# The gate projection of a recurrence phase: three reduced-precision products per block of weights, or one plain float32 product

### What is the reference?

```python
proj = rms_norm(h, norm_gain) @ w_in          # rows x 1024 @ 1024 x IN_COLS
att, rcols, g_r = split_projection(proj)      # g_r: the 512 gate columns of the recurrence heads
q, k, v, g_a = attn_qkv(att, ...)             # g_a: the 512 gate columns of the attention heads
o_a = chunk_band_attention(q, k, v, table)
o_r, S = rwkv_branch(rcols, prev, state, g_r, ...)   # ends in  y * silu(g_r)
z = concatenate([o_a * silu(g_a), o_r])
h = h + z @ w_out
```

### What does the change do?

The gate weights (2 x 8 x 512 words per partition) and the activations are loaded straight into the place from which TensorE reads them, as plain float32. The splits on ScalarE, VectorE and GpSimd and their semaphores go. Each `k` is one plain float32 matmul: 8 per half, 16 per tile, in ten blocks of one or two by the new `GATE_BLOCKS` (one key, 19.6, became 21.7). The first four weight blocks are loaded when the projection's last products have been made, the other four in the recurrence's second round; TensorE waits for all four blocks of a half before its first product.

```diff
-        self.gate_w = [self.place("gate_w_" + n, [P, 2, KT, AW], AT_X + i * KT * D, F32R) for i, n in enumerate(("hi", "lo"))]
+        self.gate_w = self.place("gate_w", [P, 2, KT, AW], AT_X)
+        self.last_gate_x = self.place("last_gate_x", [P, KT, P], AT_GATE_X)
...
-        FIRST_GATES = ([(0, 10), (1, 17), (2, 30), (3, 31), (4, 33), (5, 34)],
-                       [(6, 12), (7, 13), (8, 22), (9, 26.1), (10, 27), (11, 28.5)])
-        GATE_BLOCKS = (((1.1, 5), (3.2, 5), (5.2, 5), (7.3, 5), (9.3, 4)), ((13.4, 4), (17.5, 4), (19.6, 4), (23.6, 4), (28.9, 8)))
-        FIRST_SPLITS = (4, 5), (6, 7)
-        GATE_W_AT = ((13, 14), (14, 15), (15, 18), (18.5, 23.5))
+        FIRST_GATES = ([(0, 10), (1, 17), (2, 30), (3, 33)], [(4, 13), (5, 22), (6, 26.1), (7, 28.5)])
+        GATE_BLOCKS = (((1.1, 2), (3.2, 1), (5.2, 2), (7.3, 1), (9.3, 2)), ((13.4, 2), (17.5, 2), (21.7, 1), (23.6, 2), (28.9, 1)))
...
             def load_gate_w(i):
-                sp.dma_start(x_raw[i % 2][:].rearrange("p k n -> p (k n)"), io["w_gate"][i]).then_inc(gate_w_loaded[i % 2], 16)
+                j, ks = gate_blocks[i]
+                sp.dma_start(gate_w[:, j, ks, :].rearrange("p k n -> p (k n)"), io["w_gate"][i]).then_inc(gate_w_loaded[j], 16)
...
-            def split_x(t):
-
-                wait(pool, gate_written, 2 * t)
-                for i in range(2):
-                    ks = slice(4 * i, 4 * i + 4)
-                    pool.wait_ge(x_hi_ready, 2 * t + i + 1)
-                    nc.gpsimd.tensor_tensor(x_lo[:, ks, :], x_raw[t % 2][:, ks, :], x_hi[:, ks, :].bitcast(F32), ALU.subtract).then_inc(x_lo_ready, 1)
...
-                for i in range(2):
-                    ks = slice(4 * i, 4 * i + 4)
-                    nc.scalar.activation(x_hi[:, ks, :], x_raw[t % 2][:, ks, :], ACT.Copy).then_inc(x_hi_ready, 1)
...
                 for i in range(first, first + n):
-                    k, m = divmod(i, 2) if i < 2 * KT else (i - 2 * KT, 2)
                     if i == 0:
                         wait(pe, gate_copied, 2 * t + j)
-                    if m == 0 and k % 4 == 0:
-                        pe.wait_ge(x_hi_ready, 2 * t + k // 4 + 1)
-                    if m == 2 and k % 4 == 0:
-                        pe.wait_ge(x_lo_ready, 2 * t + k // 4 + 1)
-                    if t == 0 and m == 0 and k % 2 == 0:
-                        pe.wait_ge(w_lo_ready, 4 * j + k // 2 + 1)
-                    x, w = ((x_hi, w_hi), (x_hi, w_lo), (x_lo, w_hi))[m]
-                    mm = nc.tensor.matmul(ps_gate[:], x[:, k, :], w[:, j, k, :], start=i == 0, stop=i == 3 * KT - 1)
-                    if j == 1 and i == 2 * KT - 1:
-                        mm.then_inc(x_hi_read, 1)
-                if first + n == 3 * KT:
+                        if j == 0:
+                            pe.wait_ge(gate_x_loaded[t % 2], 16 * (t // 2 + 1))
+                        if t == 0:
+                            pe.wait_ge(gate_w_loaded[j], 16 * KT // 2)
+                    mm = nc.tensor.matmul(ps_gate[:], gate_x(t)[:, i, :], gate_w[:, j, i, :], start=i == 0, stop=i == KT - 1)
+                if first + n == KT:
                     mm.then_inc(gate_written, 1)
```

More of the change, by code:

```diff
@@ L124, in __init__ @@
         self.gate_w_loaded, self.gate_x_loaded = [[sem(f"{n}{i}") for i in range(2)] for n in ("gate_w_loaded", "gate_x_loaded")]
-        self.gate_w_hi, self.gate_w_lo = sem("gate_w_hi"), sem("gate_w_lo")
-        self.gate_x_hi, self.gate_x_lo = sem("gate_x_hi"), sem("gate_x_lo")
         self.out_w_loaded, self.out_w_hi, self.out_w_lo = [sem(f"out_w_loaded{i}") for i in range(4)], sem("out_w_hi"), sem("out_w_lo")
@@ L878, in rwkv_projection_phase @@
         x_hi, x_lo = ([shared.shift_x_first[m], at(f"x_{n}1", [P, KT, GT, P], AT_X + 2 * m * GT * D, F32R)] for m, n in enumerate(("hi", "lo")))
-        (gate_hi, gate_lo), (gate_x_hi, gate_x_lo) = shared.gate_w, shared.gate_x
+        gate_w = shared.gate_w
         xs_first, r_consts, r_params = shared.xs, shared.consts, shared.params
@@ L920, in done @@
             return (first_unit[g + 1] + 1 - j) // 2
-        GATE_AT = (0, 4, 7, 9)
         def splits(g, m):
@@ L960, in load_gate_w @@
             def load_gate_w(i):
-                wait(sp, shared.gate_w_lo, i)
-                sp.dma_start(w_raw[0][:].rearrange("p k n -> p (k n)"), io["w_gate"][i]).then_inc(shared.gate_w_loaded[i % 2], 16)
+                sp.dma_start(gate_w[:, 0, 2 * i:2 * i + 2, :].rearrange("p k n -> p (k n)"), io["w_gate"][i]).then_inc(shared.gate_w_loaded[0], 16)
             def load_xs(t):
@@ L1005, in _ @@
                     if g == GROUPS and c == 0:
-                        load_gate_w(1)
+                        for i in range(2):
+                            sp.wait_ge(projected[i], done(GROUPS - 1, i))
+                        for i in range(2):
+                            load_gate_w(i)
                     if g == GROUPS and c == 1:
@@ L1023, in _ @@
                         store_v(DEC)
-                        load_gate_w(4)
-                        sp.wait_ge(shared.gate_x_lo, 2)
-                        sp.dma_start(w_raw[1][:].rearrange("p k n -> p (k n)"), io["w_gate"][5]).then_inc(shared.gate_w_loaded[1], 16)
                         sp.wait_ge(v_raw_stored, 16 * (DEC + 1))
@@ L1038, in _ @@
                     if g == 1:
-                        load_gate_w(0)
-                        sp.dma_start(w_raw[1][:], io["xT"][0]).then_inc(shared.gate_x_loaded[0], 16)
+                        sp.dma_start(w_raw[0][:], io["xT"][0]).then_inc(shared.gate_x_loaded[0], 16)
                     if g == GROUPS - 1:
@@ L1086, in store @@
                     act.dma_start(io["xs_T"][c, :, first(g) * P:(first(g) + n) * P], out[q % 2][:, 0:n * P]).then_inc(stored[q % 2], 16)
[L1088 to L1098, removed]
             for k in range(4, KT):
@@ L1140, in _ @@
                             split_x(g + 1, k)
[L1141 to L1144, removed]
             for j in range(2):
@@ L1160, in split_x @@
                                         ALU.subtract).then_inc(x_lo_ready, 1)
[L1162 to L1169, removed]
             for k in range(4, KT):
@@ L1193, in _ @@
                             split_x(g + 1, k)
[L1194 to L1197, removed]
         @block.tensor
@@ L1297, in rwkv_phase @@
         states = at("states", [P, PAIRS, NS, HD], AT_GATE_X + 2 * D)
-        (w_hi, w_lo), (x_hi, x_lo), x_raw = shared.gate_w, shared.gate_x, shared.raw
+        gate_w, (x_hi, x_lo), x_raw = shared.gate_w, shared.gate_x, shared.raw
         (out_hi, out_lo), z_gate, z_att, z = shared.out_w, shared.z_gate, shared.z_att, shared.z
@@ L1394, in rwkv_phase @@
         gate_w_loaded, gate_x_loaded, gate_written, gate_copied = shared.gate_w_loaded, shared.gate_x_loaded, sem("gate_written"), sem("gate_copied")
-        gate_stored, w_hi_ready, w_lo_ready, x_hi_ready, x_lo_ready = sems2("gate_stored"), shared.gate_w_hi, shared.gate_w_lo, shared.gate_x_hi, shared.gate_x_lo
+        gate_stored = sems2("gate_stored")
         set_up, run_ready, head_sums_ready = sem("set_up"), sem("run_ready"), sem("head_sums_ready")
@@ L1406, in rwkv_phase @@
         w_written, w_ready, q_written, z_ready, y_ready = sem("w_written"), sem("w_ready"), sem("q_written"), sem("z_ready"), sem("y_ready")
-        y_crossed, x_hi_read = sem("y_crossed"), sem("x_hi_read")
+        y_crossed = sem("y_crossed")
         rhs_written, rhs_ready, u_written, u_ready = sem("rhs_written"), sem("rhs_ready"), sem("u_written"), sem("u_ready")
@@ L1483, in rwkv_phase, with gate_x @@
         gate_blocks = [(j, slice(k, k + 2)) for j in range(2) for k in range(0, KT, 2)]
-        def gate_block(ap):
-            return ap.rearrange("p k n -> p (k n)").rearrange("p (k n) -> p k n", k=2)
+        def gate_x(t):
+            return shared.last_gate_x if t == DEC else x_raw[t % 2]
         XS_STORES = [shift_stores(j, len(SHIFT_UNITS)) for j in range(2)]
@@ L1553, in load_gate_w @@
             def load_gate_w(i):
-                sp.dma_start(x_raw[i % 2][:].rearrange("p k n -> p (k n)"), io["w_gate"][i]).then_inc(gate_w_loaded[i % 2], 16)
+                j, ks = gate_blocks[i]
+                sp.dma_start(gate_w[:, j, ks, :].rearrange("p k n -> p (k n)"), io["w_gate"][i]).then_inc(gate_w_loaded[j], 16)
             def load_gate_x(t):
-                sp.dma_start(x_raw[t % 2][:], io["xT"][t]).then_inc(gate_x_loaded[t % 2], 16)
-            last_w = len(gate_blocks) - 1
+                sp.dma_start(gate_x(t)[:], io["xT"][t]).then_inc(gate_x_loaded[t % 2], 16)
             for j in range(2):
                 sp.wait_ge(shared.xs_stored[j], 16 * XS_STORES[j])
[L1562 to L1565, removed]
             def store_gates(t, j):
@@ L1572, in first_gates @@
                     yield 12.1
+                    for i in range(4, len(gate_blocks)):
+                        load_gate_w(i)
                     store_gates(0, 0)
```

(17 more changed lines are left out.)

### Where does the old version spend its time?

How to read it: one execution, slowest core, us unless ns; L and a number is a source line. 1 busy time by engine, 2 the same in 40 slices (tenths; PEclk the granted TensorE clock), 3 DMA queues, 4 the chain that set the end, 5 groups by cost and what they waited for, 6 DMA issues and landing times. The chain is left out here.

```text
span 1647.2 us, 46699 instructions
## 1 busy us (share of the span) xinstructions
PE 1586.8 (96%) x20178; PEld 1295.4 (79%) x20178; DVE 804.6 (49%) x1152; ACT 879.3 (53%) x1833; POOL 502.3 (30%) x355
## 2 busy tenths in 40 slices
PE   6999999999999899999988999999999998999999
PEld 5788888888888788899986877777877776777787
DVE  4344544454444530111236677677677678533432
ACT  6565666666655531122247677777677676223320
POOL 2523221222120012221223456456456456400000
PEclk9999999999999999999999999999999999999999
DMA  6322211122113543433353223223223225286652
GB/s 243 95 75 93 73 48 60 56 73 60 60 43 121 202 128 116 137 102 114 109 182 125 62 77 102 68 77 102 68 77 101 69 95 200 81 305 222 210 175 77
DMA packets 136301, 184.43 MB, mean 112 GB/s; under 512 B 59153, under 2 KB 88337, under 8 KB 135842
## 3 DMA queue, kind: packets, MB, share of 16 engines
q1 hardware_dynamic: 129186, 170.83, 32.3%
q10 hardware_dynamic: 6912, 10.62, 1.8%
HBM read 122.42 MB, written 59.55 MB: 110 GB/s over the span
## 5 line engine op out<-in xcount | busy, mean ns | idle before, releaser
L681 PE MATMUL a_ps_proj<-a_w_hi,a_x_hi 128*128 128x512 f32 x384 | 156.4, 407 | 0.0
L681 PE MATMUL a_ps_proj<-a_w_hi,a_x_lo 128*128 128x512 f32 x384 | 150.6, 392 | 0.0
L681 PE MATMUL a_ps_proj<-a_w_lo,a_x_hi 128*128 128x512 f32 x384 | 150.1, 391 | 0.0
L589 DVE SCALAR_TENSOR_TENSOR a_stage<-a_ps_s,a_new_bias 128x256 f32<-128x256 f32 x64 | 27.2, 425 | 237.9 <-PE a_ps_s L708 237.9
L2519 PE MATMUL r_ps_gate<-gate_w_hi,gate_x_hi 128*128 128x512 f32 x272 | 119.3, 439 | 4.7 <-PEq L66 3.5
L1185 DVE SCALAR_TENSOR_TENSOR j_out<-j_ps,j_rest,j_part 128x512 f32<-128x512 f32 (+2 forms) x45 | 29.0, 644 | 170.4 <-ACT j_last_cols L1129 129.8
L2519 PE MATMUL r_ps_gate<-gate_w_lo,gate_x_hi 128*128 128x512 f32 x272 | 111.9, 411 | 0.0
L362 POOL TENSOR_TENSOR a_xT<-a_xT,a_row 128x1024 f32<-128x1024 f32 x17 | 40.5, 2380 | 228.1 <-DMA a_row<-scratch_rstd 222.1
L473 ACT ACTIVATE a_stage<-a_stage,a_small 128x640 f32<-128x640 f32 (+4 forms) x128 | 95.8, 751 | 1.2 <-DVE a_small L597 1.2
L1059 POOL TENSOR_TENSOR j_v_prev<-j_v_prev,shift_x 128x512 f32<-128x512 f32 x17 | 22.3, 1313 | 229.5 <-DMA j_v_prev<-scratch_v_raw 217.5
L708 PEld LDWEIGHTS a_ps_s<-a_kT,a_qT 64*128 64x128 f32 x592 | 60.0, 186 | 33.1 <-issue 28.0
(11 more groups left out here) (412 smaller groups left out, 4674.1 us busy)
## 6 DMA issues: line engine op xcount, KB each, us to landing
a_xT<-in_x_T SPq DMA_DIRECT2D x17, 512.0 KB, 3.3
scratch_xT<-a_xT SPq DMA_DIRECT2D x17, 512.0 KB, 2.6
raw<-scratch_xT SPq DMA_DIRECT2D x17, 512.0 KB, 5.4
scratch_gates<-r_gate_out SPq DMA_DIRECT2D x34, 256.0 KB, 2.9
z_gate<-scratch_gates SPq DMA_DIRECT2D x17, 512.0 KB, 4.0
a_x<-in_x_prompt SPq DMA_DIRECT2D x16, 512.0 KB, 3.5
o_x<-in_x_prompt SPq DMA_DIRECT2D x14, 512.0 KB, 5.0
out_y_prompt<-o_y SPq DMA_DIRECT2D x14, 512.0 KB, 2.9
```

The costliest lines, as they stand in the source:

```text
L589: nc.vector.scalar_tensor_tensor(out=out[:, :, OLD:WIN], in0=ps_new, scalar=SCALE, in1=new_bias[:, 2 * c:2 * c + 2, :], op0=ALU.mult, op1= ...
L681: mm = nc.tensor.matmul(ps_proj[:], a[n % 2][:, k, :], w[:, k, g * AW:(g + 1) * AW], start=(k == 0 and i == 0), stop=(k == KT - 1 and i == 2))
```

### What were the times without the change?

| | before |
|---|---|
| median of the timed runs | 1645.35 us |
| the profiled execution's own time | 1649.03 us |
| its span in the trace | 1647.2 us |
| TensorE busy | 1586.8 us, 96% |
| VectorE / ScalarE / GpSimd busy | 804.6 / 879.3 / 502.3 us |
| mean granted TensorE clock | 0.992 |
| all waits of TensorE that the trace lists from 800 to 1380 us, summed | 20.8 us |
| gate matmuls (all on L2519) | 3 groups of 272 |

### What was expected?

TensorE was taken to bound the recurrence phase. The sum was 1645 + 50 (plain products) - 5 (waits lost at the phase's start) + 4 (new waits) = about 1694 us, range 1680 to 1709 us.

### Faster or slower?

Change in run time: +4.0%.

The changed kernel takes 1714.31 us (median of 5 executions, 1706.74 to 1716.82) against 1646.21 us for the kernel before (5 executions, 1644.6 to 1649.35): 68 us more, a ratio of 1.0399 with a 95% interval of 1.0373 to 1.0426. The forecast was 1694 us, so slower as foretold, but 20 us more than its middle and above its range. The profiled execution is the fastest of the five, 1706.74 us with a span of 1705.0 us, 57.8 us longer than the span before. The mean granted TensorE clock of the five is higher for the two fastest and lower for the three slowest, among which it does not order the times: 0.991 (1706.74 us), 0.990 (1710.7), 0.984 (1714.31), 0.986 (1715.9), 0.986 (1716.82).

What follows compares the result with a forecast made beforehand.

Steps and rivals of the forecast that it cites:

- TensorE bounds the phase, so the products' time counts in full: Recurrence phase, 800 to 1380 us: TensorE waits only 20.8 us, so plain products add 0.18 us per k, 50 us.
- Entering and leaving a block cost the same, about 0.2 us: Gate blocks in each tile: still ten blocks, so entering and leaving, about 0.2 us a block, cost the same.
- The start of the phase gives back about 5 us, by waits that go: Start of the recurrence phase: with nothing to split, a few of its waits go, about 5 us back.
- "0 to 10 us" of new waits, put in the sum as 4: Chain behind shorter gate blocks, eight products to one at 28.9: waits of some tenths, 0 to 10 us over all tiles.
- "The splits that go were off the path": Removed copies and subtractions on ScalarE and GpSimd: shorter queues, can give back no more than the 20.8 us of waits.
- The rival, that a full product costs only 0.62 us per k: Gate products: 616 ns records are half-row products; shorter by 0.07 us per k, 19 us, to about 1625 us; chance 0.06.

### Why the prediction missed

The main cause of the 68 us is in two parts. The larger is TensorE's own time: for each block of 128 input channels (a k) a plain float32 product of 512 columns is two records 0.429 us apart, 0.858 us, where three float32r products take 0.697 us. The kernel with three gate products instead of one at the tile's end, so that TensorE no longer waits there, still took 36.7 us more than the kernel before (1687.15 against 1650.45 us; the changed kernel itself took 1717.27 us beside them). The second is a wait at each tile's end, most of it by a collision of GpSimd and VectorE: with GpSimd's multiplication held back until VectorE's masking product was done, and nothing else altered, the changed kernel took 1690.9 us instead of 1717.27 us, 26 us less.

- **TensorE bounds the phase, so the products' time counts in full: right, and the term too large.** The forecast took 0.18 us more per k and 50 us in all. Measured by the start distances it is 0.16 us and 44 us; with the waits at tile ends gone the kernel was 36.7 us slower. Too large by 6 to 13 us, which hid a part of the waits that the forecast missed. The estimate read a record's length less an assumed tail (0.435 us) and took 0.69 us for the three; the distances say 0.858 and 0.697 us. In the profile of the kernel without these waits the phase began 3 us earlier than before (861.3 against 864.5 us); the rest of the 44 - 36.7 us is not resolved.
- **Entering and leaving a block cost the same, about 0.2 us: right,** 1.91 us for two products and 1.06 us for one.
- **The start of the phase gives back about 5 us, by waits that go: not shown.** The first head-sum product, early in the phase, began 4.1 us earlier in the first profile of the change (860.4 against 864.5 us), but only 0.4 us earlier in the second (864.1 us). One difference is the clock: from 857 to 859 us it was granted at 1.00 in the first of them, and at 0.50 in the second and in the kernel before. How much of the 4 us is clock is open.
- **"0 to 10 us" of new waits, put in the sum as 4: this step failed.** There were 28.3 us of them, 1.75 us at each tile's end. The forecast saw that the gate block at the tile's end, behind which GpSimd, VectorE and ScalarE prepare the next level, fell from eight products to one, 1.95 to 1.06 us. That is 0.9 us a tile, or 14 us for 16 tiles, if the chain behind has no slack; it was not followed to VectorE and ScalarE to see whether there was any. There was hardly any, about 0.2 us: with GpSimd held, 0.7 us a tile were still waited for.
- **"The splits that go were off the path", and their removal can only give back: this step failed too, and weighs most.** They were off the path, but GpSimd's subtraction waited for the gate products, and so kept GpSimd still while VectorE's product on the path ran. Without it GpSimd's next multiplication starts 0.07 us ahead of that product, which then takes 1.74 us instead of 0.69 us. With the splits kept and only the blocks moved, the subtraction itself came early and the product also took 1.74 us: that kernel was 37 us slower than the kernel before, and 9 us slower with GpSimd held.
- **The clock was left out of the sum.** After a tile's end with 1.8 us of wait TensorE's granted clock fell to 0.50 for 3.4 us in four places of the stage, and a block that takes 1.98 us took 3.45 us. No kernel that had its waits at tile ends cut (two or three products at the end; GpSimd held, with or without the splits) shows such a stretch between 900 and 1380 us. About 11 us of the 26 that holding GpSimd back brought lay in such tiles. That the waits bring the stretches is argued from this agreement; no run set the clock by itself. The first five executions spread by 10 us with their mean clock, 0.991 for the fastest and 0.984 to 0.986 for the three slowest.
- **The rival, that a full product costs only 0.62 us per k: wrong,** 0.858 us.

The costs do not simply add: more cover at the end (30 us back) and GpSimd held (26 us back) remove the same wait. How both together would do was not run.

### What carries over to other kernels?

To trade split float32r products for plain float32, compare start distances, not record lengths: here 3 x 0.232 us against 2 x 0.429 us, so the plain form loses 0.16 us per k wherever TensorE has no other wait. When work off the path is removed, look at what that engine does next and beside which operation of the path it will run: here a VectorE product with two SBUF operands went from 0.69 to 1.74 us when a GpSimd one began 0.07 us earlier. And see that the work that covers a chain on other engines lasts as long as the chain: one product moved there was worth about 15 us twice, which is near its own time in all 17 tiles (14.6 us).

### What was not expected of the hardware?

- A GpSimd and a VectorE multiplication of 128x512, both from SBUF, that start 0.07 us apart run nearly one after the other: 1.27 us, and 1.74 us for what takes 0.69 us alone. The order of starts decides here: where GpSimd began 0.57 us after VectorE, VectorE still took 0.69 us. And the length goes with what is left of GpSimd's work: in the last tile of the kernel before, VectorE's same product began 1.04 us after a GpSimd subtraction of 3.33 us and took 2.84 us. It ended 0.55 us after the subtraction, and the 1.74 us product ended 0.54 us after its multiplication.

```profile
1384.10 3.33 POOL L1801 TENSOR_TENSOR out_w_lo<-raw,out_w_hi 128x1024 fp32r<-128x1024 f32 x1
...
1385.14 2.84 DVE L2119 TENSOR_TENSOR r_z_mat<-r_bm,consts 128x512 f32<-128x512 f32 x1
```

- With waits of 1.75 us at the tiles' ends, stretches at 1.2 GHz came in the middle of a stage in which TensorE is otherwise busy; with waits of 0.7 us there, and of 1.1 us with two products at the tile's end, none came. The kernel with splits and the change's blocks shows it most, by stretches of 100 us (clock 0.95, 0.97, 0.97):

```profile
900.00:1000.00 100.00, 92.72 (x2324) 72.11 (x2324) 63.21 (x101) 64.41 (x144) 45.49 (x35) 0.95 0.21 63
1000.00:1100.00 100.00, 92.14 (x2367) 72.00 (x2359) 64.96 (x103) 66.27 (x146) 49.08 (x39) 0.97 0.26 76
1100.00:1200.00 100.00, 92.81 (x2372) 72.65 (x2371) 63.79 (x103) 65.56 (x145) 49.62 (x39) 0.97 0.26 76
```

- In the kernel before, a gate block with work on the full 128x128 array directly behind it has only half of the 0.2 us for entering and leaving: eight float32r products and the head-sum product after them are 1.95 us apart, 8 x 0.232 and 0.1 us. That is no rule: in the changed kernel one plain product and the head-sum product after it are 1.06 us apart, 0.858 and again 0.2 us. Why the two differ is open.
